# Two branch gates: the sigmoid applied at the evacuation inside the delta rule

**Profile.** One profiled execution on the slowest core, in us unless ns is written; L12 is line 12 of the kernel. 1 busy time (PEld: TensorE's weight loads), 2 busy tenths in 40 slices (PEclk: granted clock), 3 DMA queues, 4 the chain that ended last, 5 costly groups with the idle time before them and its releaser, 6 DMA issues.

```text
span 3014.1 us, 38314 instructions
## 1 busy us (share of the span) xinstructions
PE 2883.0 (96%) x15292; PEld 2443.9 (81%) x15292; DVE 1934.4 (64%) x2858; ACT 1537.6 (51%) x2235; POOL 73.8 (2%) x99
## 2 busy tenths in 40 slices
PE   7999998899999999988999999999999999999999
PEld 6879987678878799876788878887888878887887
DVE  5556987575565569876755676465646765567645
ACT  5544744355555447443655545555545445564554
POOL 0000000000000000000000000000000000000000
PEclk9999999899999999998999999999999999999999
DMA  7534510245555444102455525543555555453552
GB/s 280 188 134 161 175 50 22 101 168 204 189 180 189 138 161 171 54 22 92 166 210 189 177 94 208 184 175 112 200 189 181 192 185 184 158 195 109 187 183 83
DMA packets 127809, 470.03 MB, mean 156 GB/s; under 512 B 14494, under 2 KB 14654, under 8 KB 126480
## 3 DMA queue, kind: packets, MB, share of 16 engines
q1 hardware_dynamic: 124560, 453.08, 43.0%
q0 software_dynamic: 3072, 14.51, 1.4%
HBM read 466.48 MB, written 1.05 MB: 155 GB/s over the span
## 4 chain that ended last, share of the span: by engine, by line
PE 80%; DVE 12%; ACT 5%; issue 2%; POOL 1%; DMA 0%; SPq 0%; POOLq 0%; ACTq 0%; DVEq 0%
PE ps L590 77%; DVE w_lo_part L1966 2%; DVE hc L2273 2%; PE ps L767 2%; DVE conv_acc L2198 1%; ACT w_hi_part L1421 1%; PE ps L627 1%; DVE wx_lo_part L1966 0%; DVE h_lo_part L2009 0%; ACT wx_hi_part L1421 0%; DVE x_res L2110 0%; DVE zs L2416 0%; ACT gdn_rhs L1696 0%; POOL gdn_gate L2762 0%; DVE x_res L2168 0%
## 5 line engine op out<-in xcount | busy, mean ns | idle before, releaser
L1966 DVE TENSOR_TENSOR w_lo_part<-w_raw,w_hi_part 128x1024 fp32r<-128x1024 f32 x459 | 552.8, 1216 | 346.9 <-ACT w_hi_part L1421 344.5
L1421 ACT ACTIVATE w_hi_part<-w_raw 128x1024 fp32r<-128x1024 f32 x459 | 477.5, 1054 | 402.4 <-PE ps L590 402.1
L590 PE MATMUL ps<-w_hi_part,h_hi_part 128*128 128x512 f32 (+1 forms) x1348 | 542.3, 402 | 32.6 <-DVE w_lo_part L1963 8.3
L590 PE MATMUL ps<-w_hi_part,h_lo_part 128*128 128x512 f32 (+1 forms) x1348 | 528.6, 392 | 0.0
L590 PE MATMUL ps<-w_lo_part,h_hi_part 128*128 128x512 f32 (+1 forms) x1348 | 528.0, 392 | 0.0
L1966 DVE TENSOR_TENSOR wx_lo_part<-wx_raw,wx_hi_part 128x1024 fp32r<-128x1024 f32 x222 | 268.2, 1219 | 203.2 <-ACT wx_hi_part L1421 201.2
L1421 ACT ACTIVATE wx_hi_part<-wx_raw 128x1024 fp32r<-128x1024 f32 x222 | 231.6, 1055 | 226.5 <-PE ps L590 226.4
L590 PEld LDWEIGHTS ps<-w_hi_part,h_hi_part 128*128 128x128 f32 x1348 | 258.3, 192 | 91.5 <-issue 18.9
L590 PEld LDWEIGHTS ps<-w_hi_part,h_lo_part 128*128 128x128 f32 x1348 | 257.7, 191 | 54.7
L590 PEld LDWEIGHTS ps<-w_lo_part,h_hi_part 128*128 128x128 f32 x1348 | 258.9, 192 | 48.5
L590 PE MATMUL ps<-wx_hi_part,h_hi_part 128*128 128x512 f32 x684 | 271.4, 397 | 6.9 <-ACT lv L1759 2.2
(11 more groups left out here) (437 smaller groups left out, 4899.1 us busy)
## 6 DMA issues: line engine op xcount, KB each, us to landing
w_raw<-in_weights SPq DMA_DIRECT2D x569, 512.0 KB, 3.3
wx_raw<-in_weights SPq DMA_DIRECT2D x288, 512.0 KB, 3.3
row<-in_rows POOLq DMA_DIRECT2D x8, 1024.0 KB, 4.9
row<-in_rows POOLq DMA_DIRECT2D x8, 512.0 KB, 4.0
const<-in_const SPq DMA_DIRECT2D x1, 1088.0 KB, 16.0
x_res<-in_x SPq DMA_DIRECT2D x2, 512.0 KB, 6.8
ple_p<-in_p POOLq DMA_DIRECT2D x4, 256.0 KB, 4.7
out<-x_res SPq DMA_DIRECT2D x2, 512.0 KB, 2.6
```

What stands on the lines that cost most here:

```text
L590: return nc.tensor.matmul(out, lhsT, rhs_, start=start, stop=stop, skip_group_check=True)
L1421: A(hi_of(s)[:, 0:wd], raw_of(s)[:, 0:wd], ACT.Copy).then_inc(*up("w_hi", u))
L1966: V.tensor_tensor(lo_of(s)[:, 0:wd], raw_of(s)[:, 0:wd], hi[:, 0:wd], ALU.subtract).then_inc(*up("w_lo", u))
```

**Starting point.**

| | before |
|---|---|
| median of 3 runs | 3017.79 us (3016.14 to 3019.17) |
| the profiled execution, its own time | 3015.88 us |
| its span in the trace | 3014.1 us |
| TensorE (PE) busy | 2883.0 us, 96% |
| VectorE (DVE) busy | 1934.4 us, 64% |
| ScalarE (ACT) busy | 1537.6 us, 51% |
| chain that ended last | PE 80%, DVE 12%, ACT 5% |

**Computes.**

```python
h = rmsnorm(x, mix_norm_pre[i])
p = h @ mix_w_in[i]
qkv, z, beta_logit, a_logit, glu_in, gates = jnp.split(p, SPLITS, axis=-1)
y_a = gated_deltanet(qkv, z, beta_logit, a_logit, ...)
y_b = conformer_conv(glu_in, ...)            # ends in silu(layernorm(h)) @ w_o + b_o
g_a, g_b = jnp.split(jax.nn.sigmoid(gates), 2, axis=-1)
y = (g_a * y_a + g_b * y_b) @ mix_w_out[i]
x = x + rmsnorm(y, mix_norm_post[i])
```

**Change tried.** The sigmoid takes the place of the plain copy in the evacuation of each half product of the gates. The four separate sigmoids of a layer behind the delta rule are dropped, and VectorE waits for the evacuations instead.

```diff
@@ side (ScalarE)
                     act.wait_ge(*when("w_used", ("product", f"{tag}.{what}", half)))
-                    A(out[:, :, half * BANK:(half + 1) * BANK], ps[:, 6:8, :], ACT.Copy).then_inc(*up("evacuated", (f"{tag}.{what}", half)))
+                    A(out[:, :, half * BANK:(half + 1) * BANK], ps[:, 6:8, :], ACT.Sigmoid).then_inc(*up("evacuated", (f"{tag}.{what}", half)))
@@ gdn_out (ScalarE)
-                for t in range(NT):
-                    A(ga[:, t, :], ga[:, t, :], ACT.Sigmoid).then_inc(*up("opened", (tag, "ga", t)))
                 act.wait_ge(*when("ln_center", tag))
                 A(hsq, hc[:, :, :], ACT.Square).then_inc(*up("ln_square", tag))
                 weights(KC // 2)
-                for t in range(NT):
-                    A(gb[:, t, :], gb[:, t, :], ACT.Sigmoid).then_inc(*up("opened", (tag, "gb", t)))
                 act.wait_ge(*when("ln_norm", tag))
@@ gdn_out (VectorE)
                 for t in range(NT):
-                    dve.wait_ge(*when("opened", (tag, "ga", t)))
+                    dve.wait_ge(*when("evacuated", (tag + ".ga", 1)))
                     V.tensor_tensor(ga[:, t, :], ga[:, t, :], acc(4, t), ALU.mult).then_inc(*up("gdn_read", (tag, t)))
...
                 for t in range(NT):
-                    dve.wait_ge(*when("opened", (tag, "gb", t)))
+                    dve.wait_ge(*when("evacuated", (tag + ".gb", 1)))
```

**Estimate beforehand.** TensorE was taken to set the whole kernel's time. A gain of 6.1 us behind the delta rule less 3.2 us for table loads inside it made 2.9 us faster, 3014.9 us, range 3009.5 to 3019.5.

**After the run.** New time over old: 0.9968, so close to no change.

The changed kernel took 3008.9 us (median of 8 runs, 3005.79 to 3012.94) against 3018.61 us of the kernel before (8 runs, 3016.14 to 3021.22): a ratio of 0.9968, 95% interval 0.9958 to 0.9978, that is 9.7 us faster (6.6 to 12.7).

What follows compares the result with a forecast made beforehand.

Steps and rivals of the forecast that it cites:

- load and sigmoids held up the square and so TensorE: Behind the delta rule, ScalarE's table load (1.28 us) and two sigmoids (2.00 us) delay the square; TensorE idles 3.03 us.
- the 3.03 us of idle time in each layer: Behind the delta rule, nearly all TensorE idle time waiting for the square comes back: 6.1 us in both layers.
- gb's sigmoids lay where nobody waits: Further behind the delta rule, ScalarE isn't waited for, so dropping the sigmoids of gb gives nothing.
- two more table loads a layer cost 1.6 us inside it: Inside the delta rule, sigmoids between exponentials add two table loads a layer: 1.6 us a layer, 3.2 us in both.
- 1.28 us into the second half of each layer: In the delta rule's second half, the evacuation lies on the chain before TensorE, so a load costs its whole 1.28 us.
- the loads cost 0.2 us in the first half of a layer: In the delta rule's first half, the load makes key products ready at 395.1 against VectorE's taking at 394.87: 0.2 us delay.
- longer stops that cost clock: Rival: longer stops inside the delta rule lower TensorE's granted clock for matmuls behind; about 3019.5 us, no separate chance given.
- the load ahead of the exponentials: Inside the delta rule, the load before the second half's exponentials falls into ScalarE's idle time, costing about 0.1 us.

**Why the prediction was wrong.**

The kernel became 9.7 us faster because TensorE no longer stops for ScalarE's square behind the delta rule, and that stop had cost about 6.3 us in each of the two layers, 12.6 us in all: 3.2 us of idle time, and 3.1 us because the 32 narrow matmuls behind it then ran at a granted clock of 0.50. The two more table loads a layer inside the delta rule take some 3 to 4 us of it back. With the square alone moved ahead of ga's two sigmoids, and no table load added, the kernel took 3005.13 us against 3019.21.

- That load and sigmoids held up the square and so TensorE, and that the narrow matmuls would begin right behind the matmuls ahead of them: right. The time from the output product to them fell from 6.03 to 2.84 us.
- That this gives back the 3.03 us of idle time in each layer, 6.1 us in both, and no more: this is the step that failed. The term measured 12.6 us. The forecast counted the idle time in the row and took the 6.96 us of the 32 matmuls in the same row for fixed work. They were at half speed: with the stop filled by 12 useless matmuls, and the square as late as before, they took 3.6 us and the kernel 3011.93 us; with a stop of 3.16 us put back into the changed kernel they took 6.83 us again and it took 3022.45 us. The forecast did think of the clock, but only as a loss behind longer stops inside the delta rule, not as a gain where a stop goes.
- That gb's sigmoids lay where nobody waits and give nothing: right, the rest of the branches took 45.2 us before and 44.9 to 45.1 after.
- That two more table loads a layer cost 1.6 us inside it, 3.2 us in both: the sum came out in size, but by luck, for the places and the way did not. The changed kernel with the stop put back was 3.9 us slower than the kernel before (interval 1.2 to 6.6), and the changed kernel took 3.8 us more than the kernel with the square alone moved. The forecast put 1.28 us into the second half of each layer, because the evacuation lies on the chain there. But that half took 104.3 to 106.7 us in the three kernels without the loads (the kernel before, the one with the square moved and the one with the stop filled), and 104.8 to 106.5 us in the two with them (the changed kernel, and the same with the stop put back): nothing of the 1.28 us shows.
- That the loads cost 0.2 us in the first half of a layer: wrong for the second layer. There the half took 94.9 to 95.0 us without the loads and 98.1 us in both kernels with them; in the first layer it took 95.2 to 96.2 us without and 96.7 and 95.1 us with them. In the second layer TensorE's stop grew from 1.05 us before to 2.44 us after, and the clock stayed low for some 10 us instead of some 7. VectorE took the first key products there 2.3 us later, counted from the layer's first transposition, and not 0.2 us. So what the forecast named as its rival, longer stops that cost clock, is what the profiles show in one layer; why only there stays open. Nor is the price the same in every run: the changed kernel's eight runs fall into two groups, 3005.8 to 3007.1 us at a granted clock of 0.979 or 0.980 over the whole run, and 3010.7 to 3012.9 us at 0.977 or 0.978, and the profile is of the second group.
- That the load ahead of the exponentials falls into idle time of ScalarE and costs about 0.1 us: the trace agrees in the main for the second half of the first layer. ScalarE's wait of 0.91 us for VectorE ahead of the second exponential is gone and its next one shrinks from 0.68 to 0.58 us; the work behind that wait began 8.85 us after the half's first transposition against 8.57 before, 0.3 us later.

Of the price of a load, the Trainium skill says in "ScalarE: Activation LUTs", section "What ACT_TABLE_LOAD costs", that each switch takes some 1283 ns for the load and 1380 ns for a drain. The 1.28 us are in the trace. The drain is not: the last work ends at 392.78, the load begins at 392.80 and the sigmoid at 394.10, 1.32 us in all; here the measurement decides.

**What to carry to other kernels.**

A stop of TensorE is priced as its idle time and the slower matmuls behind it: read the granted clock, and the length of the same instruction elsewhere, on both sides of the stop before its worth is put into a sum. Where one engine waits for another, first look at the order of the other's own list: moving the square ahead of two sigmoids gave 14.1 us, while moving the sigmoids to another stage gave 9.7 us, because it pays for table loads. Functions of one table belong together; a sigmoid laid between exponentials brings a load at each change.

**What the runs showed of the hardware.**

The 32 narrow matmuls keep TensorE busy without a gap, and yet the clock is low behind them in all kernels: in the changed one they run at 0.93 on the mean, and the matmuls of 128x512 after them start 0.43 us apart for about the first six to eight and 0.23 us apart later, with the stop and without it. So the clock also fell where TensorE had not stood idle right before: behind matmuls of one column that followed one another without a gap.

The timeline of the changed kernel, second layer, shows the change back:

```profile
1417.79 0.63 PE L590 MATMUL ps<-w_hi_part,h_lo_part 128*128 128x512 f32 x1
1418.22 0.58 PE L590 MATMUL ps<-w_hi_part,h_hi_part 128*128 128x512 f32 x1
1418.64 0.39 PE L590 MATMUL ps<-w_lo_part,h_hi_part 128*128 128x512 f32 x1
```
